# The last tile of a retention pass: no state update, and gate groups in four banks with four silu buffers

### Which function is being tuned?

```python
def step(state, inp):
    qi, ki, vi = inp
    o = jnp.einsum('bchk,bhkv->bchv', qi * q_dec[None, :, :, None], state)
    state = chunk_dec[None, :, None, None] * state + jnp.einsum(
        'bchk,bchv->bhkv', ki * k_dec[None, :, :, None], vi)
    return state, o
...
_, o_cross = lax.scan(step, s0, xs)        # the last state is not used
o = o_intra + jnp.moveaxis(o_cross, 0, 1)
...
ret = _head_groupnorm(_retention(qh, kh, vh), ret_gn_w[l]).astype(x.dtype)
y_ret = jnp.einsum('bse,ed->bsd', jax.nn.silu(og) * ret, w_ret_out[l])
```

### What was edited?

Tile 15 computes no state increments and doesn't update the state, which nothing reads afterwards. The third and fourth gate groups go to banks 0 and 1 instead of 2 and 3, and so do the seventh and eighth. The silu results rotate through four half-buffers (scr 5 twice, scr 4's second and scr 6's first half) instead of two, for all 32 gate groups.

```diff
@@ R_D(t)
-            for h in range(4):
+            for h in range(4 if t < 15 else 0):
                 d_ap = pa[bd[h // 2]][:, (h % 2) * 256:(h % 2 + 1) * 256]
                 mm(d_ap, ("pa", bd[h // 2]), kh_b[p2][:, h * 128:(h + 1) * 128], [SH(3, p2)],
                    vt_b[p2][:, h * 256:(h + 1) * 256], [vtk[p2]], True, True)
...
-            for h in range(4):
+            for h in range(4 if t < 15 else 0):
                 d_ap = pa[bd[h // 2]][:, (h % 2) * 256:(h % 2 + 1) * 256]
                 st_ap = state[:, h * 256:(h + 1) * 256]
...
@@ r2(j, tb, bg, eng)
-            si = len(r2_done) % 2
+            sg, sgk = ((scr[5][:, 0:512], SH(5, 0)), (scr[5][:, 512:1024], SH(5, 1)),
+                       (scr[4][:, 512:1024], SH(4, 1)), (scr[6][:, 0:512], SH(6, 0)))[len(r2_done) % 4]
             r2_done.add((j, tb))
-            sg = scr[5][:, si * 512:(si + 1) * 512]
-            S.op("act", lambda e: e.activation(out=sg, in_=pa[bg], func=AF.Silu), reads=[("pa", bg)], writes=[SH(5, si)])
+            S.op("act", lambda e: e.activation(out=sg, in_=pa[bg], func=AF.Silu), reads=[("pa", bg)], writes=[sgk])
             dst = Y[:, j, tb * 512:(tb + 1) * 512]
             S.op(eng, lambda e: e.tensor_tensor(out=dst, in0=sg, in1=dst, op=ALU.mult),
-                 reads=[SH(5, si), ("Y", j, tb)], writes=[("Y", j, tb)])
+                 reads=[sgk, ("Y", j, tb)], writes=[("Y", j, tb)])
@@ the tiles' loop, last tile
-                r2(0, 2, 2, "dve")
+                r2(0, 2, 0, "dve")
...
-                r2(1, 0, 3, "dve")
+                r2(1, 0, 1, "dve")
...
         r2(1, 1, 2, "dve")
         r2(1, 2, 3, "dve")
         R_D2(15)
-        r2(2, 0, 2, "dve")
+        r2(2, 0, 0, "dve")
         R_E(14)
-        r2(2, 1, 3, "dve")
+        r2(2, 1, 1, "dve")
         r2(2, 2, 2, "dve")
```

### Where does the old version spend its time?

The page is one execution under the profiler, slowest core; times in us unless marked ns, Lnnn a source line. Parts: engine busy times, 40 slices in busy tenths (PEclk is TensorE's granted clock), DMA queues, the critical chain, the costliest instruction groups (busy, mean ns, idle before and its releaser), DMA issues.

```text
span 1303.2 us, 18942 instructions; the slowest of 8 cores (1295.8 to 1303.2 us)
## 1 busy us (share of the span) xinstructions
PE 1217.7 (93%) x6198; PEld 582.1 (45%) x6320; DVE 516.2 (40%) x957; ACT 432.3 (33%) x732; POOL 485.4 (37%) x501
## 2 busy tenths in 40 slices
PE   2577999999999999999899999999999999999997
PEld 0243444444444455555444444454444444444443
DVE  5465466776422267776217333420000450000145
ACT  2363454222212147777532223343320113331011
POOL 1268000100100068887654222256640136663012
PEclk9888999999999999999999999999999999999999
DMA  9949810576744220000682222994645549845223
GB/s 170 207 124 192 147 48 1 80 114 93 101 67 65 32 51 1 2 2 1 100 144 81 97 99 81 177 211 66 94 69 79 118 136 184 131 65 92 46 90 129
DMA packets 86016, 123.30 MB, mean 95 GB/s; under 512 B 4640, under 2 KB 69152, under 8 KB 85920
## 3 DMA queue, kind: packets, MB, share of 16 engines
q0 software_dynamic: 67632, 70.26, 37.6%
q1 hardware_dynamic: 15984, 43.43, 10.2%
q10 hardware_dynamic: 2304, 8.39, 1.7%
HBM read 175.54 MB, written 16.78 MB: 148 GB/s over the span
## 4 chain that ended last, share of the span: by engine, by line
PE 86%; DMA 5%; DVE 3%; issue 2%; ACT 2%; POOL 1%; DVEq 0%; POOLq 0%; ACTq 0%; SPq 0%
PE PS L306 83%; DMA ring<-w_in 3%; PE PS L481 1%; DMA scr<-x_main 1%; DVE AR L985 1%; PE PS L1023 1%; DMA scr<-x_pre 1%; ACT Z L489 1%; DVE Y L468 0%; ACT X L489 0%; DVE scr L441 0%; POOL Z L1123 0%; PE PS L950 0%; PE PS L947 0%; ACT Y L457 0%
## 5 line engine op out<-in xcount | busy, mean ns | idle before, releaser
L306 PE MATMUL PS<-X,ring 128*128 128x512 bf16 x2506 | 566.7, 380 | 12.7 <-ACT scr L1047 5.9
L306 PEld LDWEIGHTS PS<-X,ring 128*128 128x128 bf16 x2560 | 249.9, 98 | 309.4 <-issue 16.1
L306 PE MATMUL PS<-ring,Z 128*128 128x512 bf16 x869 | 207.2, 389 | 15.9 <-DVE scr L564 6.0
L306 PEld LDWEIGHTS PS<-ring,Z 128*128 128x128 bf16 x896 | 88.8, 100 | 124.0 <-issue 27.6
L1286 DVE TENSOR_TENSOR AR<-PS,G_t 128x512 f32<-128x512 f32 x16 | 11.1, 692 | 294.9 <-PE PS L306 294.9
L1267 ACT ACTIVATE scr<-PS 128x512 f32<-128x512 f32 x128 | 76.3, 597 | 140.8 <-PE PS L306 89.5
L306 PE MATMUL PS<-Y,ring 128*128 128x512 bf16 x506 | 119.5, 379 | 0.3
L306 PE MATMUL PS<-ring,X 128*128 128x512 bf16 x493 | 115.3, 379 | 3.4 <-DVE AR L985 2.6
L306 PE MATMUL PS<-ring,Y 128*128 128x512 bf16 x501 | 112.7, 379 | 0.6
L1270 POOL TENSOR_TENSOR Z<-scr 128x512 bf16<-128x512 f32 x64 | 67.0, 1050 | 37.9 <-ACT scr L1267 32.0
L1270 POOL TENSOR_TENSOR Y<-scr 128x512 bf16<-128x512 f32 x64 | 66.6, 1041 | 36.9 <-ACT scr L1267 31.4
(11 more groups left out here) (167 smaller groups left out, 1342.9 us busy)
## 6 DMA issues: line engine op xcount, KB each, us to landing
ring<-w_ff POOLq DMA_DIRECT2D x32, 1024.0 KB, 9.1
ring<-w_in POOLq DMA_DIRECT2D x17, 1024.0 KB, 21.8
ring<-w_ada POOLq DMA_DIRECT2D x12, 1024.0 KB, 11.9
scr<-x_main SPq DMA_DIRECT2D x23, 512.0 KB, 7.2
scr<-h1s SPq DMA_DIRECT2D x32, 256.0 KB, 4.9
y<-scr ACTq DMA_DIRECT2D x16, 512.0 KB, 4.6
h1s<-scr SPq DMA_DIRECT2D x12, 512.0 KB, 5.5
scr<-x_pre SPq DMA_DIRECT2D x8, 512.0 KB, 13.7
```

The lines of the kernel that those rows point to most:

```text
L306: S.op("pe", lambda e: e.matmul(out, lhsT, rhs, start=start, stop=stop), reads=list(lkeys) + list(rkeys), writes=[okey])
```

### What were the times without the change?

| | before |
|---|---|
| time, median of 3 runs (lowest to highest), us | 1303.54 (1303.44 to 1304.1) |
| the profiled execution's own time, us | 1304.79 |
| its span on the slowest core (0), us | 1303.2 |
| spans of the 8 cores, us | 1295.8 to 1303.2 |
| mean granted TensorE clock, dies 0 and 1 | 0.984, 0.981 |
| busy share PE, DVE, ACT, POOL | 93%, 40%, 33%, 37% |
| L1047 silu: first to last start, us | 612.4 to 674.0 |
| L985 state updates: first to last start, us | 471.5 to 621.6 |

### What happened to the run time?

Change in run time: -0.22%.

| | before | after |
|---|---|---|
| time, median, us | 1303.61 | 1301.35 |
| ratio after to before | | 0.9978, 95% interval 0.9971 to 0.9986 |
| the profiled execution's own time, us | 1304.79 | 1303.37 |
| its span on the slowest core (core 0 both times), us | 1303.2 | 1301.9 |
| first gate matmul to last transposes of tile 15, core 0, us | 28.21 | 23.47 |

The kernel is faster by 0.22%, 2.9 us by the ratio and 2.3 by the medians, about three fifths of the 4.7 us that were forecast. By the ratio it takes 1300.7 us, inside the range; the median in the table lies 0.15 us above the range's upper end.

What follows compares the result with a forecast made beforehand. TensorE's queue, busy 93% of the span, was taken as the bound. Removing gate-group stops would bring tile 15's last transposes 4.7 us sooner, with everything behind moving up whole: 1298.8 us, range 1296.8 to 1301.2.

Steps and rivals of the forecast that it cites:

- The third gate group starts at once in bank 0, and no stop before a gate group stays.: Last tile's TensorE queue: third group starts at about 611.0 us instead of 613.17; three stops, 5.93 us in all, vanish.
- Other chains end last then, the copy of the transposed q and k and the last gain multiplication.: Tile 15: scores wait for ScalarE's copy until 614.4 us; 15.9 us later the last gain multiplication ends, at about 630.4.
- Four state matmuls, four updates and two copies go.: Tile 15's state work disappears: four TensorE matmuls of about 0.11 us each, four VectorE updates and two ScalarE copies.
- The scores move up by 2.2 us, and the last transposes by 4.7.: Tile 15: scores start at 614.5 us instead of about 616.8, last transposes at 630.5 instead of 635.15, saving 4.7 us.
- What follows moves up whole.: Behind tile 15's last transposes, work is bound by TensorE and keeps the full 4.7 us saved.
- the way to a slower kernel: New, shorter stops still drop the clock, for longer: 6 to 7 us on top, about 1305 us; slower given 0.04.

### Why was the prediction right in kind and too large in size?

The main cause of the measured outcome: TensorE no longer waits for gate groups' banks to be read. With the four bank numbers changed alone the kernel took 1300.55 us where the kernel before took 1305.12 on the same chip, ratio 0.9969 (0.9957 to 0.9981), the whole gain; with the state update left out alone it took 1306.21 us, 1.0008 (0.9998 to 1.0017), and with two silu buffers instead of four the change was worth no less, 0.9964 (0.9953 to 0.9976).

- *The third gate group starts at once in bank 0, and no stop before a gate group stays.* Right: three stops of 1.9, 2.1 and 1.65 us on an undisturbed core became none.
- *Other chains end last then, the copy of the transposed q and k and the last gain multiplication.* Right, and the size too: these two are what TensorE waits for after the change, 1.33 and 1.97 us on the profiled core; the 15.9 us from scores to multiplication measured 15.75.
- *Four state matmuls, four updates and two copies go.* They went, but the sum rightly counted nothing for them: with them left out alone the second stop and the state's own matmuls took 1.0 us less, and the third stop 1.1 us more.
- *The scores move up by 2.2 us, and the last transposes by 4.7.* This is the term that was mis-sized. On the profiled core both came true, 2.26 us (9.83 to 7.57 behind the first gate matmul) and 4.74 us. But the scores were so late before mainly because that core's clock had fallen to the lower level behind its first stop (a granted clock of 0.60 over 4 us): eight matmuls took 2.95 us. (Undisturbed groups take 1.89 us by the same kind of row, not the 1.75 that the forecast compared with, so the slower matmuls there are 1.1 us and not 1.2; its sum doesn't use this.) On a core without the drop they stood 8.12 us behind the first gate matmul, not 9.83, so that they move up by about half a microsecond and the last transposes by about 2.8. Only two of eight cores had the drop. 1.9 us of the 4.7 were peculiar to such a core, some 1.6 by the drop and 0.3 by a longer first stop (a core with the longer stop and no drop took 26.61 us to the last transposes, against 28.21 on the profiled one and 26.28 on most); the forecast took them for a property of the kernel.
- *What follows moves up whole.* Not on every core: the stop that is left, 1.97 us, was followed by the same drop on three of eight cores, and cost 1.7 us there. With one more gate group put into that stop, the kernel took 1299.12 us, ratio to before 0.9954 (0.9941 to 0.9966), and no core showed the drop; but with two silu buffers no core did either, though its stop stayed at 1.92 us, so what sets the drop off is open. The forecast named such a drop only as the way to a slower kernel, at 6 to 7 us, and gave it no share in the likeliest case.

The mean over the eight cores of the profiled executions, 3.39 us sooner at the last transposes and 0.57 us lost behind them, makes 2.8 us, and the ratio says 2.9 (0.22% of 1303.6 us). That these agree so closely is in part luck, as each kernel has one profile. Over the same stretch the other kernels' means moved by +0.6 us (state update left out alone), -3.4 (banks alone), -3.6 (two buffers) and -5.3 (stop filled), where their ratios say +1.0, -4.0, -4.7 and -6.0: the same order, within some 1 us.

The sum leaves out two differences behind that stretch. The stage of the projections took 148.4 us on seven of eight cores before and 146.5 on all after: a stop in it was 2.1 to 2.2 us before and 1.9 after, and a drop of the clock followed it only before (on one core the granted clock was 0.66 in 5 us behind the stop before, 1.00 at the same place after). With the state update left out alone the stop was 1.7 us and the stage as short on all eight cores, with the banks alone it was 2.1 to 2.2 us and the stage as short on four, so in these profiles this part goes with the state update and not with the banks. Against it the end of the last output tile took 0.7 us more. With both the profiles would give a gain of 3.9 us, and not 2.8. Whether the shorter stage is a gain in the median execution isn't shown: with the state update left out alone the whole time was not shorter, though the execution profiled there, 1303.3 us, was the fastest of that kernel.

"Consistent bubbles" can mean that there isn't enough SBUF or PSUM for the next tile, says the Trainium skill ("Perfetto Trace Analysis", Identifying Performance Opportunities). The trace agrees: 5.7 us of stops on an undisturbed core (1.89 + 2.12 + 1.65), all before gate groups that shared two banks, were gone with two more banks in turn, though two others, 3.3 us on the profiled core, took their place.

### What carries over to other kernels?

When an engine stands still for a buffer, ask which banks have fallen idle at that point of the program; here two banks of the state's increments lay idle through most of the last tile, and four changed digits were the whole gain. Size a gain from a core, or better all cores, on which the granted clock is undisturbed: a slow stretch behind a stop on the one core that the page shows may be there on two cores of eight. And look at where the chain stops next: one independent group put into the remaining stop took some 1.8 us out of the stretch on an undisturbed core (62.0 to 62.3 us became 60.1 to 60.5).

### What did the runs show of the hardware?

- The same stop in the same program is followed by matmuls at half the clock on some cores and not on others. After the change, with 1.96 to 1.99 us of standing still, the granted clock fell to 0.50 (1.2 GHz) on three cores and stayed at 1.00 (2.4 GHz) on five, and the drop cost 1.7 us. With two silu buffers, after 1.92 us, it stayed up on all eight. That the clock has these two levels, and that activity lifts it, the Trainium skill states in "TensorE: Matmul & The Clock Gate" (What's actually happening); the rows at 0.50 and 1.00 agree.
- A drop that falls in front of another wait can cost nothing: on one core before the change the granted clock was 0.50 for 2 us behind the second stop, and its last transposes came no later than on the other core with a drop behind the first stop (28.28 and 28.21 us behind the first gate matmul), since the stop that the other cores have after it was missing there.
- In the projections' stage a stop of 2.1 to 2.2 us was followed by slow matmuls on 12 of 17 cores, one of 1.68 to 1.88 us on none of 30 (all six profiles together).
- The last output tile, from the last start of the addition of the residual (L1294) to the end, took 11.5 to 11.7 us before and with the banks alone, and 11.9 to 12.4 us in every kernel without the state update, though its instructions are the same. The cause wasn't looked for.
